# Sample attention: probabilities in block-diagonal order, four sequences in one 128-column output

**Profiler page.** One profiled execution on the slowest core, in us unless ns is written; L12 is line 12 of the kernel. 1 busy time (PEld: TensorE's weight loads), 2 busy tenths in 40 slices (PEclk: granted clock), 3 DMA queues, 4 the chain that ended last, 5 costly groups with the idle time before them and its releaser, 6 DMA issues.

```text
span 1428.7 us, 35557 instructions
## 1 busy us (share of the span) xinstructions
PE 1402.0 (98%) x16081; PEld 848.7 (59%) x16081; DVE 452.2 (32%) x954; ACT 329.5 (23%) x629; POOL 177.7 (12%) x220
## 2 busy tenths in 40 slices
PE   9999999999999889999999999999999999999998
PEld 7885899999999574354354354354344344344345
DVE  7866656655587542120120120120120120120121
ACT  6435544433463544001001001001001001001000
POOL 5723130000065531000000000000000000000100
PEclk9999999999999999999999999999999999999999
DMA  9758796545664357999999999999999999999994
GB/s 331 253 157 285 255 331 203 161 115 160 223 212 160 119 234 304 406 419 419 409 418 419 407 419 419 410 418 419 408 419 419 411 416 420 411 417 419 403 419 159
DMA packets 146429, 471.63 MB, mean 330 GB/s; under 512 B 9761, under 2 KB 81825, under 8 KB 117473
## 3 DMA queue, kind: packets, MB, share of 16 engines
q1 hardware_dynamic: 138544, 439.48, 78.8%
q0 software_dynamic: 7728, 29.82, 5.7%
HBM read 451.17 MB, written 18.09 MB: 328 GB/s over the span
## 4 chain that ended last, share of the span: by engine, by line
PE 92%; DVE 3%; DMA 2%; ACT 1%; issue 1%; SPq 1%; POOL 0%; DVEq 0%; ACTq 0%; POOLq 0%
PE psum L1181 40%; PE psum L1221 20%; PE psum L349 8%; PE psum L350 8%; PE psum L351 8%; PE psum L891 1%; DVE wlo L345 1%; DMA out_bv<-vtok_b 1%; PE psum L827 1%; ACT whi L341 1%; PE psum L876 1%; PE psum L952 1%; DMA raw<-in_w_qkv_a 1%; DMA vraw_a<-in_cache_a_v 0%; SPq L428 0%
## 5 line engine op out<-in xcount | busy, mean ns | idle before, releaser
L1181 PE MATMUL psum<-wexp,xg 128*32 128x512 f32 (+1 forms) x6144 | 579.2, 539 | 0.0
L1181 PEld LDWEIGHTS psum<-wexp,xg 128*32 128x32 f32 x6144 | 199.4, 110 | 374.8 <-issue 373.3
L1221 PE MATMUL psum<-wexp,act 128*32 128x256 f32 x5376 | 291.5, 379 | 0.0
L1974 DVE TENSOR_TENSOR am<-sg,psum 128x512 f32<-128x512 f32 (+1 forms) x48 | 26.9, 616 | 732.6 <-issue 485.2
L1221 PEld LDWEIGHTS psum<-wexp,act 128*32 128x32 f32 x5376 | 174.7, 110 | 117.1 <-issue 3.1
L349 PE MATMUL psum<-hh,whi 128*128 128x288 f32 x696 | 207.5, 298 | 3.0 <-DVE wlo L345 3.0
L350 PE MATMUL psum<-hl,whi 128*128 128x288 f32 x696 | 205.3, 295 | 0.0
L351 PE MATMUL psum<-hh,wlo 128*128 128x288 f32 x696 | 205.1, 295 | 0.0
L345 DVE TENSOR_TENSOR wlo<-raw,whi 128x2048 fp32r<-128x2048 f32 (+1 forms) x66 | 145.7, 2208 | 56.1 <-ACT whi L341 56.1
L349 PEld LDWEIGHTS psum<-hh,whi 128*128 128x128 f32 x696 | 130.8, 188 | 12.0 <-issue 8.3
L350 PEld LDWEIGHTS psum<-hl,whi 128*128 128x128 f32 x696 | 130.9, 188 | 0.1
(11 more groups left out here) (297 smaller groups left out, 1075.0 us busy)
## 6 DMA issues: line engine op xcount, KB each, us to landing
wexp<-in_w_moe SPq DMA_DIRECT2D x224, 1024.0 KB, 11.6
wexp<-in_w_moe SPq DMA_DIRECT2D x128, 768.0 KB, 10.9
raw<-in_w_gu_dense SPq DMA_DIRECT2D x22, 1024.0 KB, 5.3
wexp<-in_w_moe SPq DMA_DIRECT2D x32, 512.0 KB, 12.4
raw<-in_w_qkv_a SPq DMA_DIRECT2D x12, 1024.0 KB, 11.7
raw<-in_w_down_dense SPq DMA_DIRECT2D x16, 704.0 KB, 4.7
raw<-in_w_q_b SPq DMA_DIRECT2D x6, 1024.0 KB, 5.0
h_rows<-zeros POOLq DMA_DIRECT2D x14, 384.0 KB, 9.8
```

The costliest lines, as they stand in the source:

```text
L1181: ins = nc.tensor.matmul(ps[NG * part + r][32 * j:32 * j + 32, 0:wd], xg[:, r, 32 * k:32 * k + 32], wexp[:, q % RING, wd * j:wd * j + wd], ...
L1221: ins = nc.tensor.matmul(ps[6 + r // 2][32 * j:32 * j + 32, 256 * (r % 2):256 * (r % 2) + 256], act[:, r, 32 * kk:32 * kk + 32], wexp[:, q ...
L1974: V.tensor_tensor(am[:, r, 0:wd], sg[:, r, 0:wd], ps[NG + r][:, 0:wd], ALU.mult).then_inc(sem("gated_up"), 1)
```

**Old kernel.**

| | us |
|---|---|
| median of 3 runs | 1430.17 |
| lowest and highest | 1427.91 and 1430.83 |
| span of the profiled execution | 1428.7 |
| TensorE busy in that span | 1402.0 (98%) |
| VectorE, ScalarE, GpSimd busy | 452.2, 329.5, 177.7 |
| share of the chain of waits: TensorE, VectorE, DMA | 92%, 3%, 2% |

**Computes.**

```python
# sample attention, one sequence: past = 256 cached rows, then its 4 new rows
kseq = concatenate([cache_k(past), k_new, zeros])
vseq = concatenate([cache_v(past), v_new, zeros])
p = softmax(q @ kseq.T * scale, masked)      # (4 tokens, heads, 260)
o = p @ vseq                                 # (4 tokens, heads, 64)
# around it
x = x + o @ w_o                              # layer A, then dense SwiGLU
x = x + merge_groups(o_g) @ w_o              # layer B, then top-2-of-8 experts
```

**Modification.** The transposed probabilities of a unit of the samples are written to a cleared tile (`sblk`), in which the 8 columns of sequence s in each group of 32 columns stand in a block of their own and the other 24 are zero, so that the products of all four sequences add up in the same 128 columns of PSUM. The part for the new keys goes to a tile of its own (`spn`). So ScalarE has two copies where it had one, GpSimd clears the tile once in each layer, the products with the new values have 128 columns instead of 512, `scale_out` reads 128 columns instead of 512, and `pick_rows` has two products of 64 columns instead of eight of 16. Two semaphores of the last norm are merged into others. A product of the identity with itself into half a bank of PSUM is placed before `norm_sum`, behind a wait for both loads of the constants (`const_loaded`).

```diff
+            b["sblk"] = at(f"sblk_{tag}", off["sblk"], [P, 4 * 264])
+            b["spn"] = at(f"spn_{tag}", off["spn"], [P, P])
+            b["pvs"] = at(f"pvs_{tag}", off["pvs"], [P, P])
...
@@ GpSimd
+            def clear_probabilities(b):
+                nc.gpsimd.memset(b["sblk"][:, :], 0.0).then_inc(sem("sblk_cleared"), 1)
...
             clear_queries(A)
+            eng.wait_ge(sem("vtok_turned_a"), A["nj"])
+            clear_probabilities(A)
...
             eng.wait_ge(sem("new_keys_b"), 1)
+            eng.wait_ge(sem("normed_b"), B["nv"])
+            eng.wait_ge(sem("spread_b"), B["nrot"])
+            clear_probabilities(B)
+            eng.wait_ge(sem("sblk_cleared"), 2)
             eng.wait_ge(pieces_used, PRE - SPL + 1)
...
@@ TensorE, sample_values
                     for c in range(4):
-                        new = b["vtok"][0:NSAMP, 2, (j0 + c) * P:(j0 + c + 1) * P].unsqueeze(1).to_broadcast([NSAMP, 4, P])
-                        nc.tensor.matmul(out_bank[32 * c:32 * c + 32, :].rearrange("p (s n) -> p s n", s=4),
-                                         b["spt"][0:NSAMP, 2 * P + 32 * c:2 * P + 32 * c + 32], new, start=True, stop=False)
+                        nc.tensor.matmul(out_bank[32 * c:32 * c + 32, 0:P], b["spn"][0:NSAMP, 32 * c:32 * c + 32],
+                                         b["vtok"][0:NSAMP, 2, (j0 + c) * P:(j0 + c + 1) * P], start=True, stop=False)
...
-                                ins = nc.tensor.matmul(out_bank[32 * c:32 * c + 32, s * P:(s + 1) * P],
-                                                       b["spt"][:, half * P + 32 * c:half * P + 32 * c + 32],
+                                at_ = 2 * P * s + P * half + 32 * c
+                                ins = nc.tensor.matmul(out_bank[32 * c:32 * c + 32, 0:P], b["sblk"][:, at_:at_ + 32],
                                                        b["vraw"][slot][:, half, c * P:(c + 1) * P], start=False, stop=s == 3 and half == 1)
...
@@ TensorE, pick_rows
-                    for s in range(4):
-                        for r in range(2):
-                            ins = nc.tensor.matmul(out_bank[64 * r:64 * r + 64, 16 * s:16 * s + 16], b["pvs"][:, s * P + 64 * r:s * P + 64 * r + 64],
-                                                   pick[:, s, r], start=True, stop=True)
+                    for r in range(2):
+                        ins = nc.tensor.matmul(out_bank[64 * r:64 * r + 64, 0:64].rearrange("p (s j q) -> p s j q", s=4, j=4),
+                                               b["pvs"][:, 64 * r:64 * r + 64], pick[:, r], start=True, stop=True)
...
@@ TensorE, start
+            eng.wait_ge(sem("const_loaded"), 32)
+            nc.tensor.matmul(ps[6][:, 256:512].rearrange("p (r n) -> p r n", r=2), con("ident"), con("ident").unsqueeze(1).to_broadcast([P, 2, P]), start=True, stop=True)
             for k in range(KD):
                 norm_sum("norm_a", k)
             project(A, tiles_a, lambda m: ("norm_a", hh, hl))
...
@@ ScalarE, copy_probs
                     if kind == P_:
...
+                        nc.scalar.activation(b["pt"][:, u % 4, :], pt_bank(b, k)[:, 0:384], ACT.Copy).then_inc(sem(f"pt_copied_{tg}"), 1)
+                        return
+                    if u == 0:
+                        eng.wait_ge(sem("sblk_cleared"), 1 if b is A else 2)
                     else:
...
+                        eng.wait_ge(sem(f"spv_done_{tg}"), 4 * u)
+                    blk = b["sblk"][:, :].rearrange("p (s y) -> p s y", y=264)[:, :, 0:2 * P].rearrange("p s (k x) -> p s k x", x=32)[:, :, :, 0:8]
+                    nc.scalar.activation(b["spn"][0:NSAMP, :], pt_bank(b, k)[0:NSAMP, 2 * P:3 * P], ACT.Copy)
+                    nc.scalar.activation(blk, pt_bank(b, k)[:, 0:2 * P].rearrange("p (k s x) -> p s k x", s=4, x=8), ACT.Copy)\
+                        .then_inc(sem(f"pt_copied_{tg}"), 1)
...
@@ ScalarE, scale_out
-                    nc.scalar.activation(b["pvs"][:, :], ps[b["s_bank"]][:, :], ACT.Copy, scale=b["sst"][:, z % 2, 8:9])
+                    nc.scalar.activation(b["pvs"][:, :], ps[b["s_bank"]][:, 0:P], ACT.Copy, scale=b["sst"][:, z % 2, 8:9])
```

More of the change, by code:

```diff
@@ L179, in attention @@
             b["pt"] = nc.alloc_sbuf_tensor_at(f"pt_{tag}", [P, 4, 384], F32, offset=wlo_base + 4 * PIECE * off["pt"])
-            b["spt"] = at(f"spt_{tag}", off["spt"], [P, 384])
-            b["pvs"] = at(f"pvs_{tag}", off["pvs"], [P, 512])
+            b["sblk"] = at(f"sblk_{tag}", off["sblk"], [P, 4 * 264])
+            b["spn"] = at(f"spn_{tag}", off["spn"], [P, P])
+            b["pvs"] = at(f"pvs_{tag}", off["pvs"], [P, P])
             b["st"] = at(f"st_{tag}", off["st"], [P, 4, 20])
@@ L187, in build_program @@
         A = attention("a", HA, 1, MASK_A, dict(
-            q=0, k=9216, v=18432, p=49152, pt=2, st=55296, vT=58368, qblk=58368, pvs=62592, spt=64640, mask=96384, ps=4, units=UNITS_A,
+            q=0, k=9216, v=18432, p=49152, pt=2, st=55296, vT=58368, qblk=58368, pvs=55808, sblk=62592, spn=66816, mask=96384, ps=4, units=UNITS_A,
             keys=[(False, 67712), (False, 67712 + KS), (True, 2 * RS), (True, 2 * RS + KS), (True, 2 * RS + 2 * KS)] + [(True, KS * i) for i in range(3)]
@@ L192, in build_program @@
         B = attention("b", HB, GB, MASK_B, dict(
-            q=0, k=13824, v=18432, pt=0, pvs=27648, p=49152, vT=62976, st=29696, qblk=78848, spt=85120, mask=86656, ps=4, units=UNITS_B,
+            q=0, k=13824, v=18432, pt=0, pvs=85632, p=49152, vT=62976, st=29696, qblk=78848, sblk=24576, spn=85120, mask=86656, ps=4, units=UNITS_B,
             keys=[(True, 2 * RS + KS * i) for i in range(4)] + [(False, 30720 + KS * i) for i in range(4)],
@@ L368, in build_program @@
         POOL_SQ, WARM = 6, 4
+        ROW_SQ, ROW_ADD = 3 * KD - POOL_SQ, 2 * (KD - 1)
         NORMS = dict(norm_a=0, norm_f=1, norm_b=2, norm_b2=3)
@@ L715, in _ @@
                 if k == 1:
-                    eng.wait_ge(sem("row_squared"), 1)
+                    eng.wait_ge(sem("norm_squared"), ROW_SQ + 1)
                 else:
-                    eng.wait_ge(sem("row_added"), k - 1)
-                eng.wait_ge(sem("row_squared"), k + 1)
-                nc.gpsimd.tensor_tensor(sq[:, 0], sq[:, 0], sq[:, k], ALU.add).then_inc(sem("row_added"), 1)
+                    eng.wait_ge(sem("norm_added"), ROW_ADD + k - 1)
+                eng.wait_ge(sem("norm_squared"), ROW_SQ + k + 1)
+                nc.gpsimd.tensor_tensor(sq[:, 0], sq[:, 0], sq[:, k], ALU.add).then_inc(sem("norm_added"), 1)
             eng.wait_ge(sem("rows_ready"), 6)
@@ L951, in sample_values @@
                             for c in range(4):
-                                ins = nc.tensor.matmul(out_bank[32 * c:32 * c + 32, s * P:(s + 1) * P],
-                                                       b["spt"][:, half * P + 32 * c:half * P + 32 * c + 32],
+                                at_ = 2 * P * s + P * half + 32 * c
+                                ins = nc.tensor.matmul(out_bank[32 * c:32 * c + 32, 0:P], b["sblk"][:, at_:at_ + 32],
                                                        b["vraw"][slot][:, half, c * P:(c + 1) * P], start=False, stop=s == 3 and half == 1)
                         ins.then_inc(sem(f"spv_done_{tg}"), 1)
-                pick = con("ident").rearrange("p (j s h q) -> p s h j q", j=4, s=4, h=2)
+                pick = con("ident").rearrange("p (j s h q) -> p h s j q", j=4, s=4, h=2)
                 def pick_rows(z):
                     eng.wait_ge(sem("so_scaled"), b["z0"] + z + 1)
-                    for s in range(4):
-                        for r in range(2):
-                            ins = nc.tensor.matmul(out_bank[64 * r:64 * r + 64, 16 * s:16 * s + 16], b["pvs"][:, s * P + 64 * r:s * P + 64 * r + 64],
-                                                   pick[:, s, r], start=True, stop=True)
+                    for r in range(2):
+                        ins = nc.tensor.matmul(out_bank[64 * r:64 * r + 64, 0:64].rearrange("p (s j q) -> p s j q", s=4, j=4),
+                                               b["pvs"][:, 64 * r:64 * r + 64], pick[:, r], start=True, stop=True)
                     ins.then_inc(sem("picked"), 1)
@@ L1113, in _ @@
             ins.then_inc(sem("logits_turned"), 1)
-            eng.wait_ge(sem("row_added"), KD - 1)
+            eng.wait_ge(sem("norm_added"), ROW_ADD + KD - 1)
             for c, (t0, w) in enumerate(TB):
@@ L1314, in copy_probs @@
                             eng.wait_ge(sem(f"pv_done_{tg}"), u - 3)
-                        dst = b["pt"][:, u % 4, :]
-                    else:
[L1317 to L1320, removed]
+                        nc.scalar.activation(b["pt"][:, u % 4, :], pt_bank(b, k)[:, 0:384], ACT.Copy).then_inc(sem(f"pt_copied_{tg}"), 1)
+                        return
+                    if u == 0:
+                        eng.wait_ge(sem("sblk_cleared"), 1 if b is A else 2)
+                    else:
```

(6 more changed lines are left out.)

**After the run.** The kernel needs nearly the same time, 0.35% more.

The kernel after took 1435.56 us (median of 5 runs, 1434.01 to 1436.80), the kernel before 1430.04 us beside it. The ratio is 1.0035, with a 95% interval of 1.0024 to 1.0045: slower by 5.5 us. The span of the profiled execution is 1435.1 us, 6.4 us more than before; that execution, of 1436.80 us, is the slowest of the five.

The account below looks back on a forecast made before the run. The prediction took TensorE to bound the kernel where the change acts: 8.5 us lost at the start against about 3.3 us saved in the attention, some 5 us slower net, 1435.0 us, in a range of 1431.0 to 1438.5 us.

Parts of the forecast that it names:

- the constants land at 15.0 us: At the kernel's start, the second load of constants is issued at 7.4 us and lands 7.6 us later, at 15.0 us.
- the sums and the first tile move behind the wait whole: On TensorE, product (0.5 us), sums (about 4 us) and first tile (3.2 us) follow 15.0 us; tile ends 6.8 us later.
- The start: Delay up to the first tile's end: 6.8 us from the wait plus 1.7 us from slow products, 8.5 us.
- the slow clock: After TensorE idles 8 us at the start, products take 0.24 instead of 0.13 us for some 3.5 us: 1.7 us more.
- The four warm-up products: At the start of TensorE's work, these began slowly, taken as a sign that it begins slowly again after idling 8 us.
- The gain: Savings in attention A and attention B that reach the end, less ScalarE's second copy: about 3.3 us.
- The single savings: In each sample unit, the four products with new values save some 0.7 us; picking falls from 0.42 to about 0.1 us.
- attention A, where 2.7 us were forecast: Three savings of 0.7 us, one through earlier loads of cached values, and two of 0.3 us.
- Behind it, where 0.7 us were forecast: One saving of 0.7 us in attention B, after attention A.
- The step that the forecast had only in part: Attention B's end hangs on GpSimd's sums and the store of the values behind them; one saving of 0.7 us there.
- ScalarE's second copy: In the attention, the added copy on ScalarE takes a little of the saving back; no size given.
- the net of 5 us: Whole kernel: a delay of 8.5 us at the start against 3.3 us less in the attention, some 5 us slower.

**Why the prediction was right.**

The main cause of the slower time is the small product of the identity at the start, not the attention. It waits for the constants, and the eight sums of the norm and the whole first tile stand behind it on TensorE: the sums began at 16.5 us instead of 7.0 us. With that product and its wait alone added to the kernel before, the time rose by 10.6 us (1441.49 against 1430.89 us); with all of the change but the product moved behind the first tile, it fell by 4.5 us (1426.42 us). The two together, a net loss of 6.1 us, are near the 5.5 us that the whole change cost.

- The forecast had the constants land at 15.0 us and the start follow from there. This held: they landed at 15.37 us. The load was seen in the trace before only by its issue and its time to landing, because nothing on TensorE waited for it: the first tile took until 15.9 us anyway. The two loads of constants stand behind two weight pieces of 1 MB on SyncE's queue; of 144 and 528 KB, they took 9.5 and 7.6 us, where a load of 64 KB ahead of the pieces took 4.6 us. The Trainium skill says in "DMA: Bandwidth & Descriptors", section "Queues, rings and completion order", that on each SDMA engine descriptors are consumed in ring order; these three times agree with it, but no run here changed the order.
- The forecast had the sums and the first tile move behind the wait whole. This held: with the sums put ahead of the wait, the time was 1430.43 us, the same as before. Against the kernel before beside each, the kernel after is 5.5 us slower, the one with the sums ahead the same, and the one with the product behind the first tile 4.5 us faster. So of a loss of some 10 us the sums' place behind the wait makes about 5.5 us, and the wait in front of the first tile about 4.5 us.
- The start was forecast at 8.5 us, and in the trace after the first tile ends 10.4 us later than before. Of the missing 1.9 us, 0.5 us is the later landing and the start of the product (15.51 us for 15.0 us), 0.4 us is the first tile (3.6 us for 3.2 us), and 1.0 us is the product and the sums (7.2 us for 6.2 us). In the last term the slow clock was mis-sized: 1.7 us were given for some 3.5 us at half speed, a length taken from one wait late in the kernel before. The granted clock was 0.50 (1.2 GHz) from 16 to 20 us and 0.80 from 20 to 24 us after the wait of 8.77 us. With ten more warm-up products in that wait it stayed at 1.00, and product and sums took 4.2 us, so the slow clock cost 3.0 us. The Trainium skill says in "TensorE: Matmul & The Clock Gate", section "Part 1: The HAM clock gate", that the throttled state is the default and activity releases it; the two granted clocks agree with it. That length is not fixed: with the product alone added to the kernel before, product and sums took 5.95 us, so 1.8 us for the slow clock, near the forecast. The four warm-up products, from which the forecast also argued, do not bear on it: the longest took 1.22 us and the shortest 0.59 us, but the granted clock is recorded as 1.00 there.
- The gain was forecast at 3.3 us. The single savings were right: 0.64 us for the four products with the new values of a unit and 0.30 us for each picking. How much reaches the end is less sure. By time it is 4.5 us with the product out of the way (interval 2.7 to 6.6 us). In the trace after it is 3.3 us by the first product of the experts, and with the product moved it is 4.4 us. In attention A, where 2.7 us were forecast, 2.4 and 2.0 us came in these two traces. Behind it, where 0.7 us were forecast, 0.9 and 2.4 us came. The step that the forecast had only in part is there: attention B ends with the store of the values, and with the product moved this was issued 2.4 us earlier than before, nearly all of it carried over from before attention B, and landed 1.5 us sooner after its issue. The sooner landing was not counted in the forecast, and it is not shown to come from the change.
- ScalarE's second copy took little, as forecast: 0.27 and 0.36 us where one copy took 0.49 us, while the scaling fell from 0.68 to 0.36 us.

By the median times the loss was forecast 2.1 us too small (10.6 us measured, interval 8.0 to 13.9 us) and the gain 1.2 us too small. The two errors act in opposite directions, so it is in part luck that the net of 5 us came so near to the measured 5.5 us. Both forecasts lie inside the intervals, so the times alone do not show that either was wrong.

**What to carry to other kernels.**

Look in a diff for every new wait at the head of an engine that runs in order, however small the instruction behind it: here a product of 0.6 us at full clock, put ahead of the sums, turned a gain of 4.5 us into a loss of 5.5 us. A load that nobody waits for in the trace before still has a landing time there, in the view of its issue, and that time is what a new wait would end on. And where TensorE is made to wait, give the work behind the wait at the slow clock a range and not one figure: behind nearly the same wait it cost 1.8 us in one trace here and 3.0 us in another.

**What was not expected of the hardware.**

How long TensorE stayed at the half clock after the same wait differed. In the kernel after, the stretch from 16 to 20 us had 0.50 and that from 20 to 24 us 0.80, behind a wait of 8.77 us. With the product alone added to the kernel before, behind a wait of 8.24 us, the two stretches had:

```profile
16.00:20.00 4.00, 4.00 (x12) 2.98 (x11) 1.76 (x1) 0.00 (x0) 0.00 (x0) 0.63 1.10 348
20.00:24.00 4.00, 4.00 (x26) 3.63 (x26) 0.00 (x0) 2.28 (x2) 0.00 (x0) 1.00 1.10 348
```

The sums took 5.14 us there and 6.37 us in the kernel after. The same can be seen at the head of attention B, where both kernels wait 1.80 us for VectorE. The granted clock was low behind it in both, 0.81 from 470 to 476 us in the kernel before and 0.50 from 476 to 480 us in the kernel after, and the kernel after lost 0.8 us more by its first product of attention B. Why the length differs was not tested.
